# Rows 2 to 7 of a query projection as three-pass products, row sums from a ones column, and a different order around the seam of two layers

## The edit

- Queries: row blocks 0 and 1 stay native float32, row blocks 4, 5, 6, 7, 2, 3 follow in that order in three passes. Their six weight blocks get splits (`query_high`, `query_low`), and h1's split is made earlier.
- The halo's sum of squares and its normalisation are computed before two of the gate splits that stood ahead of them; gate splits 2 to 7 on VectorE now follow the halo's second sum.
- `own_out(4)` is made in two halves around the last head's output; `own_out(7)` stands ahead of `halo_out(5)`.
- The values get a column of ones, so that the product of probabilities and values also gives the row sums; the exponentials no longer accumulate them. Values are in four banks.
- Loads of late weights are in another order and into other buffers. Warm-ups are 14 in place of 17.

```diff
@@ -68,12 +68,14 @@
-WARM_UP_FIRST = 17
+WARM_UP_FIRST = 14
...
 LATE_SPLIT = [*range(BLK_G, BLK_OUT_B + 8)]
+QUERY_SPLIT = [*range(BLK_Q + 4, BLK_Q + 8), BLK_Q + 2, BLK_Q + 3]
+QUERY_ROWS = (0, 1, 4, 5, 6, 7, 2, 3)
@@ -243,9 +246,21 @@
+    DV = DH + 1
+
     def value_ps(qd):
-        return ps[:, 2 + qd % 2, qd // 2 * 256:qd // 2 * 256 + PER_QUAD * DH]
+        return ps[:, (2, 3, 5, 7)[qd], 0:PER_QUAD * DV].rearrange("p (h d) -> p h d", d=DV)
+
+    def value_dims(qd):
+
+        return value_ps(qd)[:, :, 0:DH] if qd < 2 else value_ps(qd)[:, :, 1:DV]
+
+    def value_sums(pair):
+
+        c = DH if pair == 0 else 0
+        banks = ps[:, 2:4] if pair == 0 else ps[:, 5:8:2]
+        return banks[:, :, c:c + (PER_QUAD - 1) * DV + 1:DV]
@@ -347,6 +367,8 @@
             return S.rows_lo, len(ROW_GROUPS)
+        if n in QUERY_SPLIT:
+            return S.w_lo_ready, BLK_Q - EARLY_BLOCKS + QUERY_SPLIT.index(n) + 1
         return S.w_lo_ready, n - EARLY_BLOCKS + 1
@@ -420,7 +443,7 @@
             sp.wait_ge(S.block_used, BLK_OUT_A)
-            for i in range(4):
+            for i in (2, 3, 0, 1):
                 load_late(i, w_q[:, 2 * i:2 * i + 2])
@@ -428,9 +451,10 @@
             load_late(6, w_gate_late[:])
-            load_late(7, w_out[:])
-            sp.wait_ge(S.block_used, BLK_Q + 4)
-            load_late(8, w_q[:, 0:4])
+            sp.wait_ge(S.block_used, BLK_Q + 6)
+            load_late(7, w_q[:, 4:8])
+            sp.wait_ge(S.block_used, BLK_K)
+            load_late(8, w_out[:])
@@ -683,12 +707,12 @@
-            def own_out(k):
+            def own_out(k, halves=(0, 1)):
...
                 pe.wait_ge(S.mixed_lo_ready, k + 1)
-                for g in range(2):
+                for g in halves:
                     n = BLK_OUT_A + 2 * (k // 2) + g
@@ -722,14 +746,15 @@
             prefix_state(last_head)
-            own_out(4)
+            own_out(4, (0,))
             head_output(last_head)
+            own_out(4, (1,))
+            head_mean(last_head)
             own_out(5)
-            head_mean(last_head)
+            own_out(6)
             halo_out(4)
-            own_out(6)
+            own_out(7)
             halo_out(5)
-            own_out(7)
             halo_out(6)
@@ -759,10 +784,16 @@
                     n = BLK_Q + 2 * (k // 2) + g
-                    if k % 2 == 0 and g == 0:
-                        late_ready(n)
-                    last = pe.matmul(ps[:, 6 + g, :], h1[:, k, own], late_rows(n)[:, k % 2],
-                                     start=k == 0, stop=k == KB - 1)
+                    if n in QUERY_SPLIT:
+                        pe.wait_ge(S.h1_lo_ready, 1)
+                        pe.wait_ge(*low_ready(n))
+                        last = three_pass(ps[:, 6 + g, :], (h1_hi[:, k], h1_lo[:, k]), part(late_parts(n), ALL, k % 2),
+                                          False, k == QUERY_ROWS[-1])
+                    else:
+                        if k % 2 == 0 and g == 0:
+                            late_ready(n)
+                        last = pe.matmul(ps[:, 6 + g, :], h1[:, k, own], late_rows(n)[:, k % 2],
+                                         start=k == 0, stop=False)
                     if k % 2:
@@ -774,19 +805,17 @@
             last.then_inc(S.halo_folded, 1)
-            queries_by_token(0)
-            queries_by_token(1)
-            queries_by_token(2)
-            queries_by_token(3)
+            for k in QUERY_ROWS[0:4]:
+                queries_by_token(k)
             pe.wait_ge(S.halo_summed, 1)
             pe.matmul(halo_mean_ps, ones[:], halo_sum[:], start=True, stop=True).then_inc(S.halo_mean, 1)
-            queries_by_token(4)
-            queries_by_token(5)
+            for k in QUERY_ROWS[4:6]:
+                queries_by_token(k)
             pe.wait_ge(S.diag_ready, 1)
...
             pe.matmul(own_norm_ps, ones[:], rms_diag[:], start=True, stop=True).then_inc(S.own_norm, 1)
-            queries_by_token(6)
-            queries_by_token(7)
+            for k in QUERY_ROWS[6:8]:
+                queries_by_token(k)
@@ -868,14 +897,14 @@
                 else:
-                    pe.wait_ge(S.values_scaled, qd - 1)
+                    pe.wait_ge(S.probs_t_late, 2)
                 for i in range(PER_QUAD):
...
                     for c in range(2):
-                        last = pe.matmul(value_ps(qd)[c * CHUNK:(c + 1) * CHUNK, i * DH:(i + 1) * DH],
+                        last = pe.matmul(value_ps(qd)[c * CHUNK:(c + 1) * CHUNK, i],
                                          probs_t[:, head, c * CHUNK:(c + 1) * CHUNK],
-                                         vb[:, c, g * DH:(g + 1) * DH], start=True, stop=True)
+                                         vb[:, c, g * DH:g * DH + DV], start=True, stop=True)
                 last.then_inc(S.pv_done, 1)
@@ -1059,6 +1088,11 @@
+
+            def query_high(n):
+                act.wait_ge(late_loaded[max(i for i, first in enumerate(LATE_GROUPS) if first <= n)], 16)
+                act.wait_ge(S.block_used, BLK_OUT_A + SPLIT_SLOTS if n >= BLK_Q + 4 else BLK_Q)
+                a.copy(late_high(n), late_blocks(n)).then_inc(S.w_hi_ready, 1)
@@ -1132,10 +1166,14 @@
             high(BLK_OUT_A + 7)
+            query_high(BLK_Q + 4)
+            query_high(BLK_Q + 5)
             keep_state(hd)
+            query_high(BLK_Q + 6)
             square_output(hd)
...
             mixed_high(hd)
+            query_high(BLK_Q + 7)
@@ -1170,28 +1208,30 @@
                     .then_inc(S.h1_even, 1)
+            act.wait_ge(S.h1_odd, KB // 2)
+            act.wait_ge(S.h1_even, KB // 2)
+            a.copy(h1_hi[:], h1[:, :, own]).then_inc(S.h1_hi_ready, 1)
+            act.wait_ge(S.halo_folded, 1)
+            a.activation(halo_sq[:].rearrange("p k c -> p (k c)"), halo_ps, ACT.Square).then_inc(S.halo_squared, 1)
+            query_high(BLK_Q + 2)
+            query_high(BLK_Q + 3)
             a.activation(y_gained[:], x1_tok[:], ACT.Square, accum_out=x1_ssq[:]).then_inc(S.x1_squared, 1)
...
             late_high_part(BLK_G + 1)
-            late_high_part(BLK_G + 2)
-            act.wait_ge(S.halo_folded, 1)
-            a.activation(halo_sq[:].rearrange("p k c -> p (k c)"), halo_ps, ACT.Square).then_inc(S.halo_squared, 1)
             act.wait_ge(S.own_rms_ready, 1)
             a.activation(q_rms[:], own_rms[:], ACT.Copy, scale=DH ** -0.5).then_inc(S.q_rms_ready, 1)
-            late_high_part(BLK_G + 3)
-            act.wait_ge(S.h1_odd, KB // 2)
-            act.wait_ge(S.h1_even, KB // 2)
-            a.copy(h1_hi[:], h1[:, :, own]).then_inc(S.h1_hi_ready, 1)
             act.wait_ge(S.halo_mean, 1)
             inverse_rms(halo_rms[:], halo_mean_ps, 1.0 / D, S.rms_logged, S.halo_rms_ready, 4)
+            late_high_part(BLK_G + 2)
+            late_high_part(BLK_G + 3)
             late_high_part(BLK_G + 4)
-            late_high_part(BLK_G + 5)
             act.wait_ge(S.own_norm, 1)
...
             a.activation(halo_sq[:], halo_x1[:], ACT.Square).then_inc(S.halo_squared, 1)
+            late_high_part(BLK_G + 5)
             late_high_part(BLK_G + 6)
@@ -1201,12 +1241,12 @@
             inverse_rms(x1_norm[:, 0:CHUNK], halo_x1_mean_ps, 1.0 / D, S.rms_logged, S.halo_rms_ready, 5)
-            for i in range(4):
-                late_high_part(BLK_OUT_B + i)
+            late_high_part(BLK_OUT_B)
+            late_high_part(BLK_OUT_B + 1)
             act.wait_ge(S.kb_turned, 1)
...
             act.wait_ge(S.vb_turned, 1)
-            a.copy(vb[:, :, 0:P], ps[:, 5, 0:2 * P].rearrange("p (b d) -> p b d", b=2)).then_inc(S.vb_ready, 1)
+            a.copy(vb_dims, ps[:, 5, 0:2 * P].rearrange("p (b g d) -> p b g d", b=2, g=KV)).then_inc(S.vb_ready, 1)
             for half in range(2):
@@ -1221,8 +1261,7 @@
                 for i in heads:
-                    last = a.activation(logits[:, i], logits[:, i], ACT.Exp, bias=neg_max[:, i:i + 1],
-                                        accum_out=row_sum[:, i:i + 1])
+                    last = a.activation(logits[:, i], logits[:, i], ACT.Exp, bias=neg_max[:, i:i + 1])
                 last.then_inc(S.exped, 1)
@@ -1239,8 +1278,8 @@
-            late_high_part(BLK_OUT_B + 4)
-            late_high_part(BLK_OUT_B + 5)
+            for i in range(2, 6):
+                late_high_part(BLK_OUT_B + i)
             exp_logits(0)
@@ -1474,6 +1513,11 @@
+
+            def query_low(n):
+                dve.wait_ge(S.w_hi_ready, BLK_Q - EARLY_BLOCKS + QUERY_SPLIT.index(n) + 1)
+                v.tensor_tensor(late_low(n), late_blocks(n), late_high(n).bitcast(F32), ALU.subtract)\
+                    .then_inc(S.w_lo_ready, 1)
@@ -1562,8 +1606,12 @@
             low(BLK_OUT_A + 7)
+            query_low(BLK_Q + 4)
+            query_low(BLK_Q + 5)
             norm_and_gate(hd)
             mixed_low(hd)
+            query_low(BLK_Q + 6)
+            query_low(BLK_Q + 7)
@@ -1595,6 +1643,7 @@
+            v.memset(vb[:, :, DH:DV], 1.0)
```

(52 more changed lines are left out.)

## What the kernel has to compute

```python
for layer in range(2):
    h = rmsnorm(x, norm_pre[layer])
    y = hgrn2_mixer(h, ...) if layer == 0 else swa_sink_mixer(h, ...)
    x = x + rmsnorm(y, norm_post[layer])

def swa_sink_mixer(h, w_in, sinks, w_out):
    q, k, v, gate = split(h @ w_in)           # 1024, 128, 128, 1024 columns
    logits = q @ band(k) * 64 ** -0.5 - slopes * dist
    m = max(max(logits), sink)
    e = exp(logits - m)
    p = e / (sum(e) + exp(sink - m))
    return ((p @ band(v)) * silu(gate)) @ w_out
```

## Where the time went without the edit

| | |
|---|---|
| time, median of 3 (lowest, highest) | 361.07 us (360.98, 361.16) |
| profiled execution: its time, span of the slowest core | 361.08 us, 359.5 us |
| TensorE busy, share of the span | 349.3 us, 97% |
| VectorE busy | 253.6 us, 71% |
| ScalarE busy | 203.0 us, 56% |
| chain of waits | TensorE 93%, VectorE 3%, ScalarE 1% |
| DMA | 42.72 MB, mean 119 GB/s |

### One profiled run, no edit

One profiled execution on the slowest core, in us unless ns is written; L12 is line 12 of the kernel. 1 busy time (PEld: TensorE's weight loads), 2 busy tenths in 40 slices (PEclk: granted clock), 3 DMA queues, 4 the chain that ended last, 5 costly groups with the idle time before them and its releaser, 6 DMA issues.

```text
span 359.5 us, 6160 instructions; the slowest of 8 cores (358.0 to 359.5 us)
## 1 busy us (share of the span) xinstructions
PE 349.3 (97%) x2050; PEld 290.1 (81%) x2050; DVE 253.6 (71%) x485; ACT 203.0 (56%) x322; POOL 6.9 (2%) x16
## 2 busy tenths in 40 slices
PE   8999999999999999999999999999999989999993
PEld 8887888888888888888888988898787765587672
DVE  4599598868877786487478557887459546697553
ACT  4794778457446726542663447374364348676742
POOL 2100200000000000000000000000000010000000
PEclk9999999999999999999999999999999999999999
DMA  7996833211301411240132013122309999940001
GB/s 180 298 307 230 224 93 105 73 58 55 113 11 59 118 58 31 74 111 21 59 109 67 2 60 118 58 91 87 117 3 272 313 311 289 335 177 2 0 2 58
DMA packets 12174, 42.72 MB, mean 119 GB/s; under 512 B 1280, under 2 KB 1552, under 8 KB 12016
## 3 DMA queue, kind: packets, MB, share of 16 engines
q1 hardware_dynamic: 11248, 39.33, 35.1%
q0 software_dynamic: 752, 2.99, 3.3%
q10 hardware_dynamic: 144, 0.02, 0.0%
HBM read 41.81 MB, written 0.52 MB: 118 GB/s over the span
## 4 chain that ended last, share of the span: by engine, by line
PE 93%; DVE 3%; issue 2%; ACT 1%; DVEq 0%; POOL 0%; ACTq 0%; POOLq 0%
PE ps L470 16%; PE ps L472 15%; PE ps L471 15%; PE ps L578 9%; PE ps L494 7%; PE ps L527 4%; PE ps L764 4%; PE ps L495 3%; PE ps L544 2%; PE ps L569 2%; PE ps L517 2%; PE ps L481 2%; PE ps L800 1%; PE ps L554 1%; PE ps L852 1%
## 5 line engine op out<-in xcount | busy, mean ns | idle before, releaser
L470 PE MATMUL ps<-h,w_hi 128*128 128x512 f32 x208 | 83.3, 400 | 0.0
L472 PE MATMUL ps<-h,w_lo 128*128 128x512 f32 x208 | 81.3, 391 | 0.0
L471 PE MATMUL ps<-h,w_hi 128*128 128x512 f32 x208 | 81.0, 389 | 0.0
L472 PEld LDWEIGHTS ps<-h,w_lo 128*128 128x128 f32 x208 | 39.0, 188 | 8.4
L470 PEld LDWEIGHTS ps<-h,w_hi 128*128 128x128 f32 x208 | 39.1, 188 | 7.7
L471 PEld LDWEIGHTS ps<-h,w_hi 128*128 128x128 f32 x208 | 39.1, 188 | 7.4
L1284 DVE TENSOR_TENSOR w_lo<-raw,w_hi 128x1024 fp32r<-128x1024 f32 x33 | 39.7, 1220 | 2.5 <-ACT w_hi L939 2.3
L494 PE MATMUL ps<-h,w_hi 128*128 128x384 f32 x128 | 38.7, 369 | 0.2 <-issue 0.2
L939 ACT CAST w_hi<-raw 128x1024 fp32r<-128x1024 f32 x33 | 34.2, 1041 | 1.5 <-PE ps L472 1.5
L495 PE MATMUL ps<-h,w_lo 128*128 128x192 f32 x128 | 32.1, 251 | 0.0
L1384 DVE TENSOR_TENSOR fs<-ps,rstd 128x1024 f32<-128x1024 f32 x8 | 9.8, 1223 | 21.1 <-PE ps L472 17.3
(11 more groups left out here) (262 smaller groups left out, 650.3 us busy)
## 6 DMA issues: line engine op xcount, KB each, us to landing
raw<-weights SPq DMA_DIRECT2D x37, 512.0 KB, 3.8
w_q<-weights SPq DMA_DIRECT2D x4, 1024.0 KB, 11.3
x_raw<-x_t SPq DMA_DIRECT2D x6, 512.0 KB, 11.0
raw<-weights SPq DMA_DIRECT2D x1, 2048.0 KB, 10.9
w_gate_late<-weights SPq DMA_DIRECT2D x1, 2048.0 KB, 23.2
w_out<-weights SPq DMA_DIRECT2D x1, 2048.0 KB, 28.8
w_q<-weights SPq DMA_DIRECT2D x1, 2048.0 KB, 14.6
raw_early<-early_rows SPq DMA_DIRECT2D x3, 384.0 KB, 9.9
```

Source lines behind the costliest of these rows:

```text
L470: pe.matmul(dst, w[0], v[0], start=start, stop=False)
L471: pe.matmul(dst, w[0], v[1], start=False, stop=False)
L472: return pe.matmul(dst, w[1], v[0], start=False, stop=stop)
```

## Timing with the edit

The kernel now needs 0.92% less time.

The changed kernel took 357.88 us (median of 4, 357.18 to 358.16) against 361.12 us (360.98 to 361.28): ratio 0.9908, 95% interval 0.9894 to 0.9921, 3.2 us faster. Its profiled execution took 357.18 us, with a span of 355.6 us on the slowest core and 354.0 us on the fastest; before, 361.08, 359.5 and 358.0.

The account below looks back on a forecast made before the run. The prediction took TensorE as the bound, busy 97% of the span. Its terms, -0.6 - 1.1 - 2.0 + 0.8 - 0.8 = -3.7 us, gave 357.4 us, between 355.8 and 359.2.

Parts of the forecast that it names:

- the start: Opening of the kernel: three fewer warm-ups let TensorE's products start earlier, -0.6 us.
- the seam: Last head to x1: four halo products behind own output fill TensorE's 0.9 us wait, plus 0.2 us of smaller gaps: -1.1 us.
- the queries: Query products: twelve go from native, 0.89 us each, to three passes, 0.72 us, with splits mostly in idle time: -2.0 us.
- a new wait: Gates to keys: six gate splits on VectorE, four before, delay the keys' scaling beyond TensorE's 2.7 us of gates: +0.8 us.
- the attention: Attention: exponentials lose their accumulator reads, so the transposes' two waits for them go, -0.8 us.
- The waits for the gated output stay: Attention: TensorE's waits for the gated output were expected to remain; no size given.

## Afterwards

### Why the prediction was right, and which of its steps were not

The forecast was 357.4 us (355.8 to 359.2), a sum of -0.6 for the start, -1.1 for the seam, -2.0 for the queries, +0.8 for a new wait and -0.8 for the attention. Measured: 357.88 us. The total was right; two of five steps were wrong in size or cause. The start gave 0.6 us less than forecast and the attention 0.4 us more, so their errors largely cancelled, and that was luck.

The main cause of the gain is the queries. TensorE is busy 97% of the span, and twelve products that were native float32 (0.86 to 0.87 us each by the distance of starts) are now three passes of 0.23 to 0.24 us. From the first query product to the first key product it took 14.24 us before and 12.24 us after (to 0.02 us on every core). With these twelve products made natively again in the changed kernel, and nothing else undone, it took 14.23 us on the two cores at the full clock.

- **Queries, -2.0 us: right.** Measured -2.00. The twelve extra splits fit into other engines' idle time: where they were kept and only the products put back, the stretch was that of before.
- **Seam, -1.1 us: right.** Measured -1.14 (15.66 to 14.52 us), and with TensorE's old order alone put back 15.68 us and the 0.9 us wait for x1 again. Own output first gives the chain of square, rms, x1 something to hide behind; halo's products have no such chain.
- **Start, -0.6 us: failed.** The step was "three fewer let the products start earlier", counted as a gain of the end. They do start 0.6 to 1.0 us earlier, but by 35 us nothing of it is left, and the last head's scores start at 279.73 us with 17 warm-ups and at 279.72 to 279.76 with 14 on the same chip. With 17 TensorE waits for no part of x on any core; with 14 it waits for one on 16 of 24 cores, up to 1.2 us, within the first 17 us (0.37 us at 11.6 us on the slowest core of the changed kernel). An engine that starts sooner than its operands can be brought only waits later. The step took the first operand's arrival for that of the stream behind it.
- **New wait, +0.8 us: right in size on the slowest core, incomplete in cause.** From the first gate product to the keys' swap the slowest core took 3.71 us against 2.99, but the mean of the cores is 3.22. VectorE's queue of six splits is what TensorE waits for: with the keys' scaling put ahead of the last two splits it took 3.00 us on all six cores at the full clock. What differs among cores is when the queue begins, and a load decides it. ScalarE squares halo's x1 behind the high part of a gate block; core 1 and core 2 of the changed kernel:

```profile
ACT w_gate_hi L1205 <- DMA w_gate_late<-weights: 1.6, 1, 1.6
...
309.06 0.63 ACT L1233 ACTIVATE halo_sq<-halo_x 128x512 f32<-128x512 f32 x1
309.80 1.07 DVE L1643 TENSOR_REDUCE halo_sum<-halo_sq 128x64 f32<-128x512 f32 x1 [2.74 <-ACT halo_sq L1233]
317.58 0.36 DVE L1684 TENSOR_TENSOR qg_raw<-ps,neg_f 128x192 f32<-128x192 f32 x1
```

```profile
306.96 0.63 ACT L1233 ACTIVATE halo_sq<-halo_x 128x512 f32<-128x512 f32 x1
307.69 1.09 DVE L1643 TENSOR_REDUCE halo_sum<-halo_sq 128x64 f32<-128x512 f32 x1 [1.05 <-ACT halo_sq L1233]
315.51 0.35 DVE L1684 TENSOR_TENSOR qg_raw<-ps,neg_f 128x192 f32<-128x192 f32 x1
```

  Core 1 waited 1.6 us for the load, core 2 not at all. From the sum to the keys both take 7.8 us (317.58 - 309.80, 315.51 - 307.69), and only core 1 makes TensorE wait, 0.64 us. The prediction had a queue of fixed start, and the keys' scaling about 1 us earlier than before (318.34); it came 0.8 us earlier on core 1 and 2.8 us earlier on core 2.
- **Attention, -0.8 us by the accumulator reads: failed in cause, mis-sized.** The stretch shrank by 1.22 us (11.20 to 9.98). With the exponentials accumulating again it took 10.32 us, so the reads are worth 0.34 us: the wait for the exponentials fell by about 0.5 us, but sums that come out of the values' products made the wait for the gated output 0.4 us longer. On cores granted a clock of 0.81 the reads were worth nothing: the changed kernel with them took 10.32 us there, variants without them 10.63. The other 0.9 us came with both ways of summing. By the traces it is VectorE's order: the second pair's bias behind one split instead of two, the low part of the first output ahead of the second pair's sums. That wasn't tested alone, so the cause of this 0.9 us stays open. "The waits for the gated output stay" missed too: one of 0.4 us went, the other grew from 0.5 to 0.7.

Why 3.2 us and not more: in the profiled execution the mean of the cores' spans fell by 4.2 us (358.98 to 354.80), the slowest by 3.9. In the other three executions the slowest span was 356.2 to 356.6 us. The time is the slowest core's, and a wait that hangs on a load's arrival counts as soon as one core of eight pays it. That this is why the other executions gained less isn't shown, as only one has a trace.

### What to carry to other kernels

Count the bound engine's passes first: here that term came out as forecast, 2.0 us, while of the four terms made of waits one missed by its whole size and one had the wrong cause. A wait that is removed is worth only what the next one on the same path leaves, so look for what the replacement makes later, as here the sums behind the values' products. When the work of the other engines is moved closer to the loads, look at every core and not at the slowest alone: here the stretch that was equal on all of them and no longer is had been tied to a transfer.

### What the hardware showed beside that

Four variants of the changed kernel ran together on one chip: queries native, TensorE's old order at the seam, 17 warm-ups, row sums by the exponentials. Their clock fell late. TensorE by stretches in the one with 17 warm-ups, core 0 (stretch, length, TensorE busy, clock, DMA share, GB/s):

```profile
296.00:300.00 4.00, 4.00 (x20) 1.00 0.97 304
300.00:302.00 2.00, 2.00 (x9) 0.95 0.97 242
302.00:304.00 2.00, 2.00 (x11) 0.81 0.95 262
...
320.00:350.00 30.00, 29.60 (x232) 0.81 0.12 39
```

0.81 lies between TensorE's two levels of 1.2 and 2.4 GHz. TensorE had been dense at 1.00 for over 290 us, and the DMA engines had been at 0.97 to 1.01 from 290 us on. Keys and values took 6.41 us instead of 5.29. All eight cores of that kernel show it from 302 us on. Where the queries were native, cores 0 and 1 kept the full clock in the profiled execution, and with the old order at the seam cores 6 and 7. The kernel before, between these runs, had 0.995 and more on all cores in 22 of 29 executions, and in three of the others two cores had a mean of about 0.966, as in the variants. On another chip the kernel before had 0.985 to 0.996 in all its runs and the changed kernel 0.99 and more on most cores; there its cores 6 and 7 fell too, but only for some 6 us, with TensorE busy throughout (core 6):

```profile
312.00:316.00 4.00, 4.00 (x26) 0.96 1.02 334
316.00:320.00 4.00, 4.00 (x20) 0.81 0.94 240
320.00:325.00 5.00, 5.00 (x53) 0.95 0.89 334
325.00:340.00 15.00, 14.09 (x147) 1.00 0.01 3
```

So the fall belongs to neither kernel alone, and what tips it wasn't found.

The Trainium skill, "TensorE: Matmul & The Clock Gate", "Seeing it yourself" in its part 1, has a third state of 13/16 (0.8125) for a whole die once three of its cores run dense matmuls, within about 5 to 20 us of the third one's start, and held while the load lasts. The 0.81 here agrees with its size. Its time doesn't: here eight cores were dense at 1.00 until 300 us. Its hold doesn't either on the second chip, where the clock came back at 321 us under load, and in two of the variants a pair of cores kept the full clock while the rest of its die had 0.81.
